# Pieces of the experts' down matrix: 256 whole rows of 1024 columns instead of 512 rows of 512 columns

### What is the reference?

```python
def swiglu(h, w_gate, w_up, w_down):
    return (jax.nn.silu(h @ w_gate) * (h @ w_up)) @ w_down      # 1024 -> 3584 -> 1024

for e in range(N_EXPERTS):
    y = y + gate_full[:, e:e + 1] * swiglu(ht, w_gate[e], w_up[e], w_down[e])
```

### What was edited?

For the experts (not for the dense SwiGLU of layer 0) a down piece is now 256 rows with all 1024 columns: 128 partitions x 2 blocks x 1024 columns, the same 1 MB and the same buffer. Each `hT` block meets both column halves in turn, so the two banks alternate after every three matmuls. The number of matmuls, their shapes and their order in one bank stay. As both banks are now finished only by the last piece, a narrow job copies both halves of its result after that piece.

```diff
+        def rows_piece(w, k0, c0):
+            r0 = k0 + c0 // COLS * 2 * P
+            return w[r0:r0 + 2 * P, :].rearrange("(b p) n -> p b n", p=P)
...
-                sp.dma_start(raw[:, n % RAW, :, :], src).then_inc(landed[n % RAW], 16)
+                dst = raw[:, n % RAW, :, :].rearrange("p b n -> p (b n)").rearrange("p (b n) -> p b n", n=src.shape[2])
+                sp.dma_start(dst, src).then_inc(landed[n % RAW], 16)
...
-                    load(J0 + i, w_piece(*piece), job)
+                    load(J0 + i, rows_piece(*piece) if piece[0] is w_down else w_piece(*piece), job)
...
                 y_free(j, 0)
-                act.wait_ge(piece_used, j * FFN_PIECES + (J0 + FFN_PIECES - 1))
-                keep_y(j, 0, slice(0, COLS), slice(4, 5))
                 if not is_last(j):
                     split_piece(J0 + 2, j + 1)
                 act.wait_ge(piece_used, j * FFN_PIECES + (J0 + FFN_PIECES))
+                keep_y(j, 0, slice(0, COLS), slice(4, 5))
                 keep_y(j, 0, slice(COLS, D), slice(5, 6))
...
+            def down_rows(n, s, half, buf, t, bank):
+                for i in range(2):
+                    b = 2 * half + i
+                    for c in range(2):
+                        last = product(ps[:, bank + c, :], hT_hi[:, buf, t, b * P:(b + 1) * P],
+                                       hT_lo[:, buf, t, b * P:(b + 1) * P], n % SPLIT, 2 * i + c,
+                                       s == 0 and b == 0, s == STEPS - 1 and b == PK - 1)
+                return last
```

More of the change, by code:

```diff
@@ L367, in load @@
                     sp.wait_ge(lo_ready, job * FFN_PIECES + n - RAW + 1)
-                sp.dma_start(raw[:, n % RAW, :, :], src).then_inc(landed[n % RAW], 16)
+                dst = raw[:, n % RAW, :, :].rearrange("p b n -> p (b n)").rearrange("p (b n) -> p b n", n=src.shape[2])
+                sp.dma_start(dst, src).then_inc(landed[n % RAW], 16)
             def load_expert(job, expert):
-                pieces = swiglu_pieces(moe_w_gate[0, expert], moe_w_up[0, expert], moe_w_down[0, expert])
+                w_down = moe_w_down[0, expert]
+                pieces = swiglu_pieces(moe_w_gate[0, expert], moe_w_up[0, expert], w_down)
                 for i, piece in enumerate(pieces):
-                    load(J0 + i, w_piece(*piece), job)
+                    load(J0 + i, rows_piece(*piece) if piece[0] is w_down else w_piece(*piece), job)
             sp.dma_start(h[:, 0, :], x[0, 0:P, :]).then_inc(x_in[0], 16)
@@ L1321, in swiglu_both_tiles @@
                         for t in range(T):
-                            last = down_blocks(n + 4 + half, s - 1, half, (s - 1) % 2, t, 4 + 2 * t)
+                            down = down_blocks if job is None else down_rows
+                            last = down(n + 4 + half, s - 1, half, (s - 1) % 2, t, 4 + 2 * t)
                         last.then_inc(piece_used, 1)
@@ L1461, in narrow_job @@
                             take(n + 4 + half, j)
-                            down_blocks(n + 4 + half, s - 1, half, (s - 1) % 2, 0, 4).then_inc(piece_used, 1)
+                            down_rows(n + 4 + half, s - 1, half, (s - 1) % 2, 0, 4).then_inc(piece_used, 1)
                             if s == STEPS - 1 and half == 0:
@@ L1470, in narrow_job @@
                     take(n, j)
-                    down_blocks(n, STEPS - 1, half, (STEPS - 1) % 2, 0, 4).then_inc(piece_used, 1)
+                    down_rows(n, STEPS - 1, half, (STEPS - 1) % 2, 0, 4).then_inc(piece_used, 1)
             def wide_job(j):
@@ L1506, in wide_job @@
                     for t in range(T):
-                        last = down_blocks(n, STEPS - 1, half, (STEPS - 1) % 2, t, 4 + 2 * t)
+                        last = down_rows(n, STEPS - 1, half, (STEPS - 1) % 2, t, 4 + 2 * t)
                     last.then_inc(piece_used, 1)
```

### Where does the old version spend its time?

The page is one execution under the profiler, slowest core; times in us unless marked ns, Lnnn a source line. Parts: engine busy times, 40 slices in busy tenths (PEclk is TensorE's granted clock), DMA queues, the critical chain, the costliest instruction groups (busy, mean ns, idle before and its releaser), DMA issues.

```text
span 1652.2 us, 19534 instructions
## 1 busy us (share of the span) xinstructions
PE 1563.5 (95%) x7406; PEld 1288.8 (78%) x7407; DVE 1161.9 (70%) x889; ACT 978.8 (59%) x833; POOL 102.8 (6%) x75
## 2 busy tenths in 40 slices
PE   7989999999797999999997999999999999998995
PEld 7867888887576887888886887888888888887884
DVE  4765554456855887544443888888888888887885
ACT  4474433335654776433333776777777777776774
POOL 2600000000001201000001001001001001000000
PEclk9999999999996999999998999999999999999997
DMA  9924655554323999555555999999999999999993
GB/s 306 304 78 130 202 180 183 197 180 154 115 66 114 354 371 369 182 178 181 196 183 175 329 364 361 357 372 354 379 376 356 380 374 362 380 364 324 373 356 136
DMA packets 221783, 441.90 MB, mean 267 GB/s; under 512 B 10536, under 2 KB 10696, under 8 KB 221712
## 3 DMA queue, kind: packets, MB, share of 16 engines
q1 hardware_dynamic: 214752, 428.44, 73.9%
q0 software_dynamic: 6960, 12.45, 2.8%
HBM read 442.09 MB, written 10.53 MB: 274 GB/s over the span
## 4 chain that ended last, share of the span: by engine, by line
PE 90%; DVE 5%; ACT 2%; issue 1%; DMA 1%; ACTq 0%; POOL 0%; SPq 0%; POOLq 0%; DVEq 0%
PE ps L1165 27%; PE ps L1167 27%; PE ps L1166 27%; PE ps L1513 1%; DVE w_lo L802 1%; PE ps L1347 1%; PE ps L1349 1%; PE ps L1348 1%; PE ps L1265 1%; ACT w_hi L515 1%; PE ps L1302 1%; PE ps L1279 1%; DVE sc L921 1%; DVE sc L905 1%; DVE h L862 0%
## 5 line engine op out<-in xcount | busy, mean ns | idle before, releaser
L802 DVE TENSOR_TENSOR w_lo<-raw,w_hi 128x2048 fp32r<-128x2048 f32 x403 | 933.7, 2320 | 337.5 <-ACT w_hi L515 335.3
L515 ACT ACTIVATE w_hi<-raw 128x2048 fp32r<-128x2048 f32 x403 | 771.5, 1915 | 333.8 <-PE ps L1167 320.3
L1165 PE MATMUL ps<-w_hi,act_hi 128*128 128x512 f32 x1376 | 545.7, 397 | 27.4 <-issue 13.0
L1167 PE MATMUL ps<-w_hi,act_lo 128*128 128x512 f32 x1376 | 539.7, 392 | 0.0
L1166 PE MATMUL ps<-w_lo,act_hi 128*128 128x512 f32 x1376 | 539.7, 392 | 0.0
L1165 PEld LDWEIGHTS ps<-w_hi,act_hi 128*128 128x128 f32 x1376 | 260.6, 189 | 86.0 <-issue 20.1
L1167 PEld LDWEIGHTS ps<-w_hi,act_lo 128*128 128x128 f32 x1376 | 260.2, 189 | 55.8
L1166 PEld LDWEIGHTS ps<-w_lo,act_hi 128*128 128x128 f32 x1376 | 260.7, 189 | 52.9
L1165 PE MATMUL ps<-w_hi,hT_hi 128*128 128x512 f32 x616 | 246.1, 400 | 0.0
L1167 PE MATMUL ps<-w_hi,hT_lo 128*128 128x512 f32 x616 | 244.1, 396 | 0.0
L1166 PE MATMUL ps<-w_lo,hT_hi 128*128 128x512 f32 x616 | 244.0, 396 | 0.0
(11 more groups left out here) (167 smaller groups left out, 887.9 us busy)
## 6 DMA issues: line engine op xcount, KB each, us to landing
raw<-in_moe_w_gate SPq DMA_DIRECT2D x112, 1024.0 KB, 7.1
raw<-in_moe_w_up SPq DMA_DIRECT2D x112, 1024.0 KB, 7.2
raw<-in_moe_w_down SPq DMA_DIRECT2D x112, 1024.0 KB, 6.8
raw<-in_ffn_w_gate SPq DMA_DIRECT2D x14, 1024.0 KB, 5.1
raw<-in_ffn_w_up SPq DMA_DIRECT2D x14, 1024.0 KB, 5.1
raw<-in_ffn_w_down SPq DMA_DIRECT2D x14, 1024.0 KB, 5.0
raw<-in_na_w_qkv SPq DMA_DIRECT2D x12, 1024.0 KB, 14.5
raw<-in_gqa_w_qkv SPq DMA_DIRECT2D x6, 1024.0 KB, 5.1
```

Of the source, the lines that this page charges most:

```text
L515: act.activation(w_hi[:, n % SPLIT], raw[:, n % RAW], ACT.Copy).then_inc(hi_ready, 1)
L802: dve.tensor_tensor(w_lo[:, n % SPLIT], raw[:, n % RAW], w_hi[:, n % SPLIT].bitcast(F32), ALU.subtract).then_inc(lo_ready, 1)
L1165: pe.matmul(out, hi, wh, start=start, stop=False)
L1167: return pe.matmul(out, lo, wh, start=False, stop=stop)
```

### How long did it take before?

| what | before |
| --- | --- |
| median of 3 runs (lowest to highest) | 1657.01 us (1654.56 to 1657.1) |
| the profiled execution's own time, its span | 1654.04 us, 1652.2 us |
| busy: TensorE matmul / VectorE / ScalarE | 1563.5 (95%) / 1161.9 (70%) / 978.8 us (59%) |
| mean granted TensorE clock | 0.977 of full speed |
| share of the chain of waits that ended last: TensorE / DMA | 90% / 1% |
| `w_hi` copy, ScalarE L515 | x403, mean 1915 ns; idle before it 333.8 us, of which 320.3 us ended by TensorE L1167 |
| `w_lo` subtraction, VectorE L802 | x403, mean 2320 ns; idle before it 337.5 us, of which 335.3 us ended by ScalarE L515 |
| loads of `moe_w_down` | x112, 1024.0 KB each, 6.8 us from issue to landing |
| packets of under 8 KB and at least 2 KB among all 221,783 | 211,016 (221,712 under 8 KB less 10,696 under 2 KB) |

### Did it help?

The kernel needs nearly the same time, 0.2% more.

| what | before | after |
| --- | --- | --- |
| median of 20 runs each, on the same chips (lowest to highest) | 1652.12 us (1648.96 to 1657.1) | 1655.28 us (1652.1 to 1661.05) |
| ratio | | 1.002, 95% interval 1.0011 to 1.003 |
| the profiled execution's own time, its span | 1654.04 us, 1652.2 us | 1654.64 us, 1652.8 us |
| busy: TensorE / VectorE / ScalarE | 1563.5 / 1161.9 / 978.8 us | 1562.5 / 1161.9 / 978.5 us |
| DMA packets in all | 221,783 | 193,111 |

The kernel is 0.2% slower, about 3.2 us. (The median of before from three runs, 1657.01 us, was 4.9 us above the one from twenty, so only the ratio is to be read.) The two profiled executions lie 0.6 us apart, which is less than either kernel's own scatter; the spans alone tell little, and the traces have to be read by stretches.

A forecast was written before the change was run, and what follows sets the result against it. TensorE was taken to set the pace in the experts' stage, with loads in slack. 1657.0 us plus 0.7 us for the late copy at the end gave 1657.7 us; the prediction was 1657.5 us, range 1651 to 1662 us.

The forecast's parts named there:

- TensorE sets the pace, the loads have slack: Experts' stage, 1100 to 1200 us: TensorE busy for all 100 us, so longer down rows most likely gain 0.
- 0.66 us at the end: End of the last job: the first copy now lies on the path, adding 0.66 us, once.
- Nothing added at the seven other ends: Other job ends: next job's fourth piece ready after 7.5 us, needed at 8.6 us; about 1 us slack, nothing added.
- A change of TensorE's cadence by the alternating banks: Experts' 1512 down matmuls: alternating banks might change their 397 ns by 8 ns either way; called unlikely, no separate chance given.
- The fear and the hope: Down matmuls: alternation costs 8 ns more each, about 1670 us, or saves 8 ns each, 12 us, about 1646 us.
- the outcome that was held likeliest: Whole kernel: time within 0.2% of before, chance 0.65, against 0.20 for faster and 0.15 for slower.

### Why was the prediction right, and one term short?

**The cause.** The kernel became 0.2% slower (1.0020, 1.0011 to 1.0030; measured again, 1.0012, 1.0001 to 1.0022) because the first half of a narrow job's result can be copied only after the job's last piece, as whole-row pieces finish both banks together. With twelve of each expert's fourteen down pieces as whole rows, the last two as before and the copy in its old place, the kernel took 1.0000 of the time before (0.9989 to 1.0012); with the late copy alone 1.0011 (1.0000 to 1.0022). The traces place 1.2 us of it: TensorE's wait ahead of the wide job (the one expert with more than 128 tokens, second of the eight) is 3.42 instead of 2.82 us, and from the last matmul to the end it takes 20.9 to 21.0 instead of 20.3 to 20.4 us. Those 1.2 us are a ratio of 1.0007. The second measurement holds it; the first has its lower bound at 1.0011, some 0.6 us above. What makes up that rest is not settled; the half clock, below, is the candidate that the traces offer.

**TensorE sets the pace, the loads have slack: right.** The forecast gain from longer rows was 0. The stretch from 1100 to 1200 us has 454 matmul records in 100 us before and after, a down piece lands 6.8 us after its issue in both, and 28,672 fewer packets brought no time. The Trainium skill, "DMA: Bandwidth & Descriptors", section "Why small descriptors are slow (HBM only)", names a fixed cost for each packet and finds joining descriptors worth it only at 256 B or less; the unchanged 6.8 us for rows of 2 KB and of 4 KB agrees.

**0.66 us at the end: right.** The stretch behind the last matmul grew by 0.6 us in all six traces with the late copy in the last job.

**Nothing added at the seven other ends: the step that failed.** The prediction held that the later copy adds nothing at any end but the last. (Of the seven, one is the wide job's own, where the order stays; six are narrow.) It reckoned when the next job's fourth piece is ready, 7.5 us against a need at 8.6 us, and that slack was real: in the kernel after, TensorE does not pause at all at the three job changes near 1150, 1270 and 1390 us. But the copies also release something else: a wide job starts in the banks that hold the narrow job's result, so TensorE waits for both copies there. It did so before, for 2.82 us, ended by the copy; the row stood in the trace of the kernel before, but the sum took an end between two narrow jobs for all of them. The missing term measured 0.60 us. In the first job alone, moving the copies ahead of the split cut the wait to 1.60 us and the kernel to 0.9995 (0.9982 to 1.0007), and four more copies lengthened it to 6.30 us and the kernel to 1.0035 (1.0024 to 1.0046). Between these two versions the time grew by 7.2 us in medians for 4.70 us more wait, so the wait counts in full. With the missing term the sum is 1.3 us instead of 0.7.

**A change of TensorE's cadence by the alternating banks: rightly held unlikely.** The fear and the hope were that alternating between two banks changes how fast the down matmuls follow each other. They take 397 ns in the median before and after, against 389 ns for gate and up, and start 234 ns apart in both kernels. Staying in one bank is not what those 8 ns come from.

**The half clock: open.** The first pair of traces suggested that the longer wait costs 2.6 us of clock besides, which the prediction did not consider. The longer wait does go with the half clock at that place (four of four traces at 3.42 us of wait, one of five at 2.82 us), and the wide job is then 1.6 to 2.9 us longer. Against a cost of that size stands the late copy in all jobs but the last, at 1.0001 (0.9992 to 1.0010). For a cost stand the versions with 1.60 and 6.30 us of wait, 7.2 us apart where the waits differ by 4.70, and the measured 3.2 and 2.1 us of the whole change where the waits explain 1.2. The traces alone do not decide: from the wide job's start to the last matmul the six with the half clock there took 978.8 us on average and the five without 977.7 us, and the unchanged kernel alone varied from 974.56 to 979.05 us. What they do show is that part of it is saved at a later job change.

**The time itself: partly luck.** The forecast, 1657.5 us, came within 2.2 us of the measured 1655.28 us because two errors offset each other: it stood on a median of three runs that twenty runs put 4.9 us lower, and the forecast difference was 0.5 us where 3.2 us, then 2.1 us, were measured. The measured 0.2% lies on the edge of the outcome that was held likeliest, within 0.2%, and its interval (1.0011 to 1.0030) reaches to both sides of that edge.

### What carries over to other kernels?

When a result is finished later, list everybody who waits for its buffer, and look at each kind of change of stage by itself: the one odd transition (here narrow to wide) can be the only one without slack, and an idle time that already ends with the moved instruction is its mark. A larger row in a load buys nothing where the engine that consumes it is busy all the time. To judge 0.1%, split the traces into stretches that repeat to 0.05 us and compare those; whole spans differ by more than the effect. What such a stretch loses is not yet what the kernel loses, as a later stretch can give part of it back.

### What did the runs show of the hardware that was not expected?

The same wait at the same place met two clocks: behind 2.82 us TensorE ran at full clock in four traces (granted clock 1.00 from 650.2 to 660.2 us) and at half, 1.2 GHz of 2.4 GHz, in one (0.66). The four are three traces of the kernel before and one with the late copy at the end alone; the one is the kernel with twelve whole-row pieces and the early copy, of which there is no second trace. Every trace at 3.42 us or more had 8 or 13 matmuls 0.43 us apart, the one at 1.60 us none. The Trainium skill, "TensorE: Matmul & The Clock Gate", section "What's actually happening", names these two levels and says that the number of slow matmuls at a kernel's start varies between runs of one kernel. Inside this kernel it varied too: 8 in one trace and 13 in the other of the same kernel at the same wait of 3.42 us.

A half clock at one job change went with a full clock at a later one: none of the six traces with slow matmuls at the wide job's start had any at the change from job 2 to job 3, and three of the five without had 8 there. Two executions with 0 and 13 slow matmuls at the wide job's start needed nearly the same time from there on (979.05 and 978.59 us), though among all eleven traces this stretch differed by up to 6.2 us. Why the later one follows the earlier was not tried.

Down matmuls are 8 ns longer than gate and up matmuls of the same shape, and start 234 instead of 227 ns apart, in both kernels and at DMA shares of 0.57 and 1.03 (the stretches from 700 and from 1100 us). What sets this stays open; the order of the banks does not.
